# A round of picks and a wait for the weight split ahead of each convolution on VectorE, in a hybrid attention and delta-rule block

**Profiler page.** How to read it: one execution, slowest core, us unless ns; L and a number is a source line. 1 busy time by engine, 2 the same in 40 slices (tenths; PEclk the granted TensorE clock), 3 DMA queues, 4 the chain that set the end, 5 groups by cost and what they waited for, 6 DMA issues and landing times.

```text
span 683.8 us, 11214 instructions; the slowest of 8 cores (661.7 to 683.8 us)
## 1 busy us (share of the span) xinstructions
PE 612.2 (90%) x4469; PEld 552.6 (81%) x4469; DVE 450.6 (66%) x710; ACT 303.3 (44%) x631; POOL 142.8 (21%) x103
## 2 busy tenths in 40 slices
PE   1559897999997999999999999994888899999888
PEld 1459696999897999999999999983766788888643
DVE  1940755378594759999999999925448765756510
ACT  4733722446675465212334224322663766463500
POOL 0441033333222122221233233401002100000000
PEclk9999998999998999999999999995999989999999
DMA  7954069455646565379444344586464440394910
GB/s 208 238 60 103 5 159 233 127 152 163 177 143 182 166 201 165 109 124 300 138 134 136 101 162 130 185 260 203 113 151 101 101 102 21 83 295 161 335 66 31
DMA packets 138854, 103.03 MB, mean 151 GB/s; under 512 B 38316, under 2 KB 127260, under 8 KB 138732
## 3 DMA queue, kind: packets, MB, share of 16 engines
q1 hardware_dynamic: 121540, 82.04, 45.2%
q10 hardware_dynamic: 17264, 20.29, 8.4%
HBM read 80.04 MB, written 22.00 MB: 149 GB/s over the span
## 4 chain that ended last, share of the span: by engine, by line
PE 66%; DMA 10%; ACT 7%; issue 7%; DVE 5%; POOL 3%; SPq 2%; ACTq 0%; DVEq 0%; POOLq 0%
PE bank L97 14%; PE bank L88 10%; PE bank L89 10%; PE bank L90 10%; DMA own_raw<-in_w_in 4%; DMA U_dram<-early_free 4%; PE bank L1257 3%; PE bank L1306 2%; PE bank L1221 2%; PE bank L649 2%; PE bank L1286 2%; PE bank L1299 2%; DMA xt<-in_x_hist 2%; PE bank L1385 2%; PE bank L1363 1%
## 5 line engine op out<-in xcount | busy, mean ns | idle before, releaser
L88 PE MATMUL bank<-h_high,w_high 128*128 128x352 f32 (+3 forms) x600 | 197.1, 329 | 4.9 <-DVE h_low L232 4.9
L89 PE MATMUL bank<-h_low,w_high 128*128 128x352 f32 (+3 forms) x600 | 193.1, 322 | 0.0
L90 PE MATMUL bank<-h_high,w_low 128*128 128x352 f32 (+3 forms) x600 | 192.8, 321 | 0.0
L88 PEld LDWEIGHTS bank<-h_high,w_high 128*128 128x128 f32 (+1 forms) x600 | 112.5, 188 | 5.9 <-ACT h_high L215 5.3
L89 PEld LDWEIGHTS bank<-h_low,w_high 128*128 128x128 f32 (+1 forms) x600 | 112.3, 187 | 0.6
L90 PEld LDWEIGHTS bank<-h_high,w_low 128*128 128x128 f32 (+1 forms) x600 | 112.3, 187 | 0.2
L857 DVE SCALAR_TENSOR_TENSOR early_free<-early_free,cw 128x1040 f32<-128x1040 f32 x48 | 85.8, 1788 | 28.5 <-ACT early_free L736 27.4
L552 POOL CAST w_high<-w_raw 128x1024 fp32r<-128x1024 f32 x24 | 28.8, 1198 | 247.8 <-PE bank L90 239.7
L699 ACT ACTIVATE early_free<-bank 128x352 f32<-128x352 f32 (+3 forms) x77 | 31.6, 451 | 96.8 <-PE bank L90 88.0
L97 PE MATMUL bank<-own_raw,h_own 128*128 128x256 f32 x256 | 61.1, 394 | 5.2 <-DMA own_raw<-in_w_in 5.2
L554 POOL TENSOR_TENSOR w_low<-w_raw,w_high 128x1024 fp32r<-128x1024 f32 x24 | 62.6, 2610 | 2.0
(11 more groups left out here) (221 smaller groups left out, 963.8 us busy)
## 6 DMA issues: line engine op xcount, KB each, us to landing
own_raw<-in_w_in SPq DMA_DIRECT2D x22, 1024.0 KB, 8.3
w_raw<-in_w_in SPq DMA_DIRECT2D x24, 512.0 KB, 9.3
y_dram<-early_free ACTq DMA_DIRECT2D x16, 576.0 KB, 3.7
branch_space<-y_dram SPq DMA_DIRECT2D x18, 512.0 KB, 5.7
early_free<-grow_dram SPq DMA_DIRECT2D x8, 576.0 KB, 7.5
U_dram<-early_free ACTq DMA_DIRECT2D x8, 576.0 KB, 6.8
branch_space<-U_dram SPq DMA_DIRECT2D x8, 512.0 KB, 7.6
branch_space<-in_w_proj_b SPq DMA_DIRECT2D x2, 2048.0 KB, 13.4
```

The costliest lines, as they stand in the source:

```text
L88: nc.tensor.matmul(out, w_high, x_high, start=(k == 0), stop=False)
L89: nc.tensor.matmul(out, w_high, x_low, start=False, stop=False)
L90: last = nc.tensor.matmul(out, w_low, x_high, start=False, stop=(k == len(ws) - 1))
```

**Old kernel.**

| what | before |
| --- | --- |
| span of the slowest core, and of all cores | 683.8 us, 661.7 to 683.8 us |
| busy PE, DVE, ACT, POOL | 612.2, 450.6, 303.3, 142.8 us |
| 270 to 300 us: PE, DVE busy of 30 us | 30.00, 29.28 |
| 390 to 420 us: PE, DVE busy of 30 us | 30.00, 29.38 |
| DVE L857 (a tap of a convolution), 48 of them | 85.8 us; min 1291, median 1302, max 3327 ns |
| DVE L835 and L837 (a round of picks), 32 of each | 39.7 and 39.2 us; 1241 and 1226 ns each |
| POOL L552 and L554 (a split), 24 of each | 28.8 and 62.6 us; 1198 and 2610 ns each |
| PE idle before L1353 for DVE L1428 | 8.2 us |
| DMA share, 440:450, 450:455, 455:460 us | 1.03, 0.90, 0.75 |
| granted TensorE clock, 450:460, 465:480 us | 1.00, 0.50 |

**Task.**

```python
h = rms_norm(x, norm_w)
p = h @ w_in
(qa, ka, va, za, qi, ki, wi, qb, kb, vb, zb, bb, ab, ga, gb) = split_columns(p)

# sparse attention: the 256 best causal keys of each query
rel = relu(einsum('bqhd,bsd->bqhs', qi_b, k_idx))
score = einsum('bqhs,bqh->bqs', rel, wi_b) * idx_scale
_, sel = lax.top_k(where(causal, score, -inf), 256)
...
# delta rule: a causal depthwise convolution of four taps, silu, then chunks of 64
qkv = causal_depthwise_conv_silu(concatenate([qb, kb, vb]), conv_w)
...
Tm = triangular_solve(eye + A, eye, lower=True, unit_diagonal=True)
```

**Patch.** VectorE's loop over the 24 slots is reordered. In a slot with a convolution it makes one round of picks first, then waits until GpSimd has split the weights of the feature three slots on, and then convolves. In a slot without one it makes four rounds at the end of the slot, as long as rounds are left. Before, slots 0 to 7 had one round and slots 8 to 13 four each; after, slots 0 to 7 have one, 8 to 11 four each, and 12 to 19 one each.

```diff
@@ -929,19 +929,25 @@
         rounds = 0
         for n in range(plan.slots):
             c = conv_no(n)
+            picks = 4 if c is None else 1
             if c is not None:
+                for _ in range(picks):
+                    pick()
+                rounds += picks
+                if rounds == TOPK // 8:
+                    hide()
+                if n + 3 <= plan.slots:
+                    dve.wait_ge(w_low_ready, n + 4)
                 conv(c)
             if 3 <= n <= H + 2:
                 weigh(n - 3)
                 weigh_u(n - 3)
             if 2 <= n <= H + 1:
                 make_u(n - 2)
-            for _ in range(1 if n < H else 4):
-                if rounds < TOPK // 8:
+            if c is None and rounds < TOPK // 8:
+                for _ in range(picks):
                     pick()
-                    rounds += 1
-                    if rounds == TOPK // 8:
-                        hide()
+                rounds += picks
             if n == H + KA:
                 dve.wait_ge(lanes_ready, 1)
             if n >= H + KA:
```

**Effect.** The edit cost 0.56% of the run time.

The changed kernel took 687.81 us (median of 43 runs) against 685.89 us (median of 42 runs of the kernel before beside them). The ratio is 1.0056, 95% interval 1.0034 to 1.0077: slower by about half a per cent, some 3.8 us.

What follows compares the result with a forecast made beforehand. Bound by TensorE and VectorE, both full from 270 to 450 us, then the last convolution's chain; 10.7 us saved, half returned, last convolution some 6 us earlier, about 5 us kept after the loads: 685.7 to 680.5 us, range 674.5 to 687.5.

Steps and rivals of the forecast that it cites:

- What sets the end: From 270 to 450 us, TensorE and VectorE full; VectorE's work reaches the end only through its last convolution, ending at 430.35.
- What the key slots do: Key slots: convolutions delayed by about 4 us in slots of 15 to 17 us, which hides.
- What the wait saves in the value slots: Value convolutions: waiting removes 2.65 us from each of four, 10.7 us in all; half returns on eliminations, 5 us.
- That the order of the picks moves nothing: Ahead of the last convolution: as many picks as before, so they move nothing there.
- That VectorE would stand nowhere: At the value convolutions: no time counted for VectorE standing at the wait; the change was said to add no work.
- the same chain: Last convolution to second half's first product: convolution and inverse's store some 6 us earlier, 8.2 us wait shrinks by as much.
- Its way to the other side: VectorE reads kk banks later, stopping TensorE in several key slots, or spread picks make the last convolution no earlier: 689 us.

Runs made afterwards that it cites:

- the second profile: The changed kernel run again unaltered, beside other follow-up runs on the same chip, against the kernel before: ratio 1.0052 (0.9990 to 1.0114).

**Why the prediction was wrong.**

The forecast was a gain, 680.5 us; the changed kernel was slower, at 1.0056 times the kernel before (687.8 against 685.9 us in the medians). The main cause: GpSimd's weight split costs VectorE 2.6 to 3.1 us when it meets a convolution or an elimination, and nothing when it meets a round of picks. The change took the picks out of slots 12 and 13 and spread them, so that hardly a split meets picks alone, and the last value convolution, which gates the second half, ends 4.8 us nearer to the end of the projections. With the picks spread and no wait in the value slots that convolution came 4.6 us nearer as well; the wait with the picks left as before is enough for 3.6 us, as VectorE stands at it.

**What sets the end: right.** The prediction said that in slots 12 to 19, where TensorE and VectorE are both full, VectorE's work reaches the end only through its last value convolution, behind which come y, the early loads, the inverse's store and, after a wait of TensorE, the first product of the second half. With the last convolution put ahead of the last round of picks and the masking of the scores (`hide`), 5.1 us of work together, that convolution ended 29.4 us ahead of the end of the projections on seven cores and no longer 24.2, and TensorE reached the first product 5.4 us after the projections and no longer 12.4 (10.8 on seven cores of the second profile). The early loads start 3.9 to 5.0 us after the last convolution on every core of the kernel before and of the changed one. The inverse itself was ready 11.6 us or more ahead of its store there, so it isn't what the store waits for.

**What the key slots do: right.** The later convolutions of the keys were said to hide in slots of 15 to 17 us. With the change in the key slots alone the last convolution ended 29.7 us ahead (29.0 before) and the kernel took 1.0006 times the time before (0.9922 to 1.0090); the eight key convolutions fell from 43.9 to 36.1 us and brought nothing that the interval can show.

**What the wait saves in the value slots: the first failed step.** The prediction took 10.7 us off the value convolutions, because waiting for the split would remove what it costs them, and gave half back on eliminations, 5 us net. The wait couldn't remove it. In the value slots VectorE is behind: of the four long convolutions of core 6 only the first met the split that the change waits for; at the other three that split was over by 21 us or more, and the one that they met was two features later. In the changed kernel's first profile VectorE stood at the wait at the first value convolution only. What the eight value convolutions take beyond an undisturbed 3.97 us each did fall, from 7.5 to 2.8 us in the mean of the cores ( core 6, from which the 10.7 came, had the most), but mostly by the new order: with the picks spread and no wait in the value slots it was 3.8 us. And what the eliminations lose to splits rose by 7.6 us (11.6 to 19.2). More than all of it came back, 7.6 us and not half: VectorE has no gap in these slots, so a split that no longer meets a convolution meets what runs next, and that was an elimination, with two inputs too.

**That the order of the picks moves nothing: the second failed step, and the main cause.** The prediction counted the picks ahead of the last convolution, found them as many as before, and put their move at nothing. Their number is the same, but not what they do for the splits. Before, slots 12 and 13 had four rounds each, and 14 of 72 splits on the eight cores met picks alone, for nothing; spread one to a slot, none of 64 did. What convolutions and eliminations lose to splits rose from 19.1 to 22.0 us. With the picks spread and no wait in the value slots at all it was 23.4 us, the last convolution ended 24.4 us ahead of the projections' end instead of 29.0, and TensorE reached the first product 11.7 us after the projections instead of 7.1. With the change in the value slots alone the kernel was slower by 1.2% (0.3 to 2.1%).

This agrees with the Trainium skill, "SBUF — State Buffer", section "SBUF: two separate sides": VectorE and GpSimd share one port pair under an exclusive lock, which a VectorE instruction with two SBUF inputs takes against a GpSimd one that reads SBUF, and whoever comes second stands until the other is done. Here the two-input taps and eliminations grew by 2.6 to 3.1 us a split, a little under the 3.4 us that an undisturbed split takes, and MAX8 and MATCH_REPLACE8 kept their 1.24 and 1.23 us.

**That VectorE would stand nowhere: wrong at one place.** The prediction has no term for it. At the first value convolution VectorE stood 1.9 us in the changed kernel (mean of the cores), since the split it waits for sits on GpSimd behind a memset that waits for DRAM. With the wait and the picks left as before it stood 5.3 us and the last convolution ended 25.4 us ahead.

**The sum.** What VectorE loses to splits grew by 2.9 us, about one split more a core, and it stood 1.9 us: 4.8 us together (22.0 plus 1.9, less 19.1). The last convolution ended 4.8 us nearer to the end of the projections, the way from there to the first product grew by 5.3 us, and the time by about 3.8 us. The prediction had the same chain with the opposite sign at its head. Its way to the other side named 689 us for a last convolution that comes no earlier; it came 4.8 us later.

**What stays open.** Why 3.8 and not 5.3 us: TensorE took 194.0 to 201.6 us for slots 0 to 11 in the seven traces after (199.3 before), 3.2 to 8.7 us of it in waits (6.5 before), and whether the shorter key convolutions help there isn't separated. The wait to the first product and the time don't agree for the kernel with the wait and no spread (9.4 us against 7.1 before, but a ratio of 0.9952 to 1.0026). That the last convolution's lateness costs time is shown by TensorE's later first product and by the time of the value slots alone (1.2%), not by the time of the kernel with the last convolution first (0.9975 to 1.0086), whose interval is too wide; with the picks spread and no wait in the value slots the interval just reaches 1 (0.9999 to 1.0092).

**What to carry to other kernels.**

Where an engine is full, moving its instructions out of the way of another engine's doesn't remove a contention; ask which instruction takes the blow instead, and keep those that lose nothing under it where the blow falls. Before a wait is put in to keep two instructions apart, see in the trace that it would still be closed when the engine gets there: here, at three of the four long convolutions, it would have been open for 21 us or more. A wait that is free for an engine that is behind is so only if what it waits for isn't itself queued behind something slow. And before counting the work ahead of the instruction that gates the rest, look at what stands right in front of it: here 5.1 us of picks and masking that nothing of this chain needed, though no run shows the time that moving them saves.

**What the runs showed of the hardware.**

- A GpSimd split slows a two-input VectorE instruction by somewhat less than its own length, CAST and TENSOR_TENSOR apart: 0.52 to 1.23 us for the one and 0.62 to 2.68 us for the other in rows of the changed kernel, 2.6 to 3.1 us a split in 422 splits. The split is slowed as well, from 1.04 and 2.37 us to 1.45 and 3.12 us in the mean of these. MAX8 and MATCH_REPLACE8 don't feel it, and neither does the split: 1.04 and 2.37 us in the mean of 35 splits that met picks alone.
- One input isn't enough to be spared: a TENSOR_SCALAR of `hide` (L843, fp32, 128x1040, one tensor input) takes 0.70 us, and 2.76 us under the split's TENSOR_TENSOR, on core 7 of the kernel with the wait and the picks as before.
- The stretch evens out its start. With the picks spread and no wait in the value slots the first value convolution began 150.5 to 153.9 us ahead of the end of the projections, depending on the core, and what VectorE lost to splits was 21.7 to 25.0 us, less on the cores that began late; the last convolution ended 24.1 to 24.6 us ahead on all eight.
- The stretch has two outcomes for the same program. On one core of eight in the changed kernel's second profile most splits met picks at least in part, the eliminations took 62.2 us instead of 69.2 to 74.2, and the last convolution ended 34.8 us ahead; one core of the kernel with the last convolution first did the same (38.9 us, 62.2 us).
